# Moving the linear attention levels of one token block ahead of the others

## The edit

Block 0's levels 0 to 5 run in steps 12 to 17 of the sliding-window attention, woven in on PE, with their masks, queries and keys on DVE and POOL; levels 6 and 7 of block 0 follow right behind it. The 24 levels of blocks 1 to 3 run afterwards: eight of them before block 0's output product, and 16 between its single products. Four gate products (`gate_half`) use one bank and are spread over that stretch. The score buffers for blocks 1 to 3 go from three to two. All six crossings run behind the output product of block 0. The diagonals of the gate rows (`diag`) are built ahead of the projections, where they were built in steps 10 and 13 of the attention; the level masks are built earlier by POOL and copied into place; the Silu of block 3's gate moves out of the attention.

```diff
         def gate_projections(s):          # PE, woven into the attention's steps
...
                 elif n < 12:
                     tok_half(C_GG, G_GG, h, (n - 4) // 2, n % 2, NB)
+                else:
+                    first_level(n - 12)
+
+            def first_level(l):
+
+                if l == 0:
+                    pe.wait_ge(proj_out, G_OUT2)
+                    kk, qq = gkT, gqT
+                else:
+                    kk, qq = gk2[:, (l - 1) % 2], gq2[:, (l - 1) % 2]
+                    pe.wait_ge(gq_ready if l < 3 else first_gq, l if l < 3 else l - 2)
+                    pe.wait_ge(gk_ready if l < 3 else first_gk, l if l < 3 else l - 2)
+                if 1 <= l <= MASKED_DVE:
+                    pe.wait_ge(first_masked, l)
+                if l == MASKED_DVE + 1:
+                    pe.wait_ge(first_copied, 1)
+                for h in range(GLA_HEADS):
+                    k, q = part(kk, qq, 0, 0, h)
+                    ins = pe.matmul(first_scores[:, level_place(h), :], k, q, start=True, stop=True)
+                ins.then_inc(first_done, 1)
...
             def plain_tok(c, x, b, ps, beside=None):
                 for k in range(KT):
+                    if beside is not None:
+                        beside(k)
                     ins = pe.matmul(ps, x[:, k, b * P:(b + 1) * P], ...)
...
-            pe.wait_ge(ga_out, NB + 2)
+            first_level(6)
+            level(0)
+            level(1)
+            first_level(7)
+            pe.wait_ge(y_done, S_END)
             group("mixed", 0, 0)
+            pe.wait_ge(first_copied, 2)
+            mixed_values(0)
+            for n in range(2, 6):
+                level(n)
+            gate_half(0, 0)
+            for n in range(6, 8):
+                level(n)
             group("mixed", 0, 1)
+            gate_half(0, 1)
+
+            def beside_first(k):
+                level(8 + k)
+                if k == 5:
+                    gate_half(1, 0)
+
+            def beside_second(k):
+                level(16 + k)
+                if k == 1:
+                    gate_half(1, 1)
+
+            group("out", 0, 0, beside_first)
+            group("out", 0, 1, beside_second)
+            for i in range(4):
+                cross(i)
+            pe.wait_ge(gate_ready, 4)
+            pe.wait_ge(ga_out, 1)
+            mixed_values(1)
             cross(4)
-            pe.wait_ge(ga_out, NB + 4)
-            group("out", 0, 0)
-            group("out", 0, 1)
             cross(5)
-            pe.wait_ge(ga_out, NB + 5)
+            pe.wait_ge(ga_out, 6)
             mixed_values(2)
             mixed_values(3)
...
         # DVE, woven into the attention's steps (ahead of the step's maxima)
-                if r in (14, 15):
+                if r in (13, 14):
                     dve.wait_ge(proj_done, G_OUT2)
-                    queries(r - 14)
-                if r in (10, 13):
-                    i = (r - 10) // 3
-                    for k in range(KT):
-                        at = 16 + 24 * i + k
-                        ins = dve.tensor_scalar(diag[i][:, k * P:(k + 1) * P], ident[:], mod[:, at:at + 1], None, ALU.mult)
-                    ins.then_inc(diag_ready, 1)
+                    queries(r - 13)
+                if r == 13:
+                    dve.wait_ge(level_ready, 1)
+                if r >= 13:
+                    masked_scores(r - 13, 0)
+                if r >= 15:
+                    queries_of_first(r - 13)
+                if r == 17:
+                    queries_of_first(5)
...
             attention(S_SWA, S_END, gate_rows)
+            queries_of_first(6)
+            masked_scores(5, 0)
+            for n in range(MASKED_DVE * (NB - 1)):
+                l, b = n // (NB - 1), n % (NB - 1) + 1
+                if b == 1 and l >= 2:
+                    queries(l)
+                masked_scores(l, b)
+                if n == 3:
+                    mixer_sum(0)
+                if n == 6:
+                    mixer_norm(0)
+            for l in (6, 7, 8):
+                queries(l)
...
             add_mixed(0)
             reciprocal_root(N_PEER, 0)
+            mixer_norm(1)
             mixer_norm(2)
             mixer_norm(3)
...
         # ACT, after the attention
+            evac_late("mixed", 0, range(1))
+            go_square(0)
+            go_root(0)
+            gate_half(0, 0)
+            act.activation(gg[:, NB - 1, :], gg[:, NB - 1, :], ACT.Silu).then_inc(gg_silu, 1)
+            evac_late("mixed", 0, range(1, 2))
+            gate_half(0, 1)
+            last_decays(7, slice(0, TOK))
+            gate_half(1, 0)
+            last_decays(8, slice(0, TOK))
+            for b in range(1, NB):
+                quadrants(6, b)
+            evac_late("out", 0, range(1))
+            gate_half(1, 1)
+            for b in range(1, NB):
+                quadrants(7, b)
+            evac_late("out", 0, range(1, 2))
+            cross(0)
+            cross(1)
+            cross(2)
+            cross(3)
             squares(N_PEER, 0)
             normed(N_PEER, 0)
+            go_square(1)
+            cross(4)
+            cross(5)
+            go_root(1)
             go_square(2)
             go_square(3)
```

More of the change, by code:

```diff
@@ L264, in proj_bank @@
         def proj_bank(g):
+            if g in (late("mixed", 0, 0), late("mixed", 0, 1)):
+                return bank[7 - (g - late("mixed", 0, 0))]
             if G_FF1 + G_ROUND <= g < G_FF1 + G_ROUND + FF_T:
@@ L288, in build, with level_half @@
         diag = [GROW[:], SCR[:, 3072:4096]]
[L291 removed]
+        def level_half(t, l, half, tokens=slice(0, TOK)):
             m = GLA_HALVES[l]
[L294 removed]
+            return t[:, :, tokens].rearrange("p j (g r) -> p j g r", r=2 * m)[:, :, :, half * m:(half + 1) * m]
         def level_place(h):
@@ L300, in build @@
         fade = [atto[:, 2 * i:2 * i + 2, :] for i in range(3)] + [XN[:, 2 * i:2 * i + 2, COLS:D] for i in range(2)]
-        fade += [SCR[:, 1024 * i:1024 * (i + 1)].rearrange("p (j t) -> p j t", j=2) for i in range(3)] + [fade[2]]
+        fade += [area(15360, 1024, b=TOK), fade[0]]
+        fade += [SCR[:, 1024 * i:1024 * (i + 1)].rearrange("p (j t) -> p j t", j=2) for i in range(2)]
+        first_keys = AREA[:, 15360:15872].rearrange("p (a j t) -> p a j t", a=2, j=2)
+        first_go = SCR[:, 2560:3072]
+        FIRST, REST = slice(0, P), slice(P, TOK)
+        built_masks = area(11264, 1024, b=P)
         masked = SCR[:, 2048:4096].rearrange("p (a b) -> p a b", b=COLS)
@@ L581, in _ @@
                 split(c)
-            pool.wait_ge(proj_done, G_OUT2)
-            link(pool.memset(levelmask[:], 1.0))
-            link(pool.tensor_copy(levelmask[:, 0, :], ident[:]))
+            link(pool.memset(built_masks, 1.0))
+            link(pool.tensor_copy(built_masks[:, 0, :], ident[:]))
             for n, m in enumerate(GLA_HALVES[:7]):
-                g = levelmask[:, n + 1, :].rearrange("p (g r) -> p g r", r=2 * m)
+                g = built_masks[:, n + 1, :].rearrange("p (g r) -> p g r", r=2 * m)
                 G = P // (2 * m)
@@ L592, in _, with keys_of_first @@
                 link(pool.affine_select(g, g, [[2 * m, G], [0, 2 * m]], ALU.is_ge, 0.0, m - 1, -1))
-            pool.sem_inc(level_ready, 1)
+            pool.wait_ge(proj_done, G_OUT2)
+            pool.tensor_copy(levelmask[:], built_masks).then_inc(level_ready, 1)
             def keys(l):
-                pool.wait_ge(fade_out, l + 1)
[L598 to L607, removed]
+                pool.wait_ge(fade_out, l + 1 + (l >= 6))
+                if l < 2:
+                    pool.tensor_tensor(gk2[:, l], gkT, fade[l], ALU.mult).then_inc(gk_ready, 1)
+                    return
+                pool.wait_ge(ga_done, (NB - 1) * l)
+                if l < 7:
+                    to, raw, fades = (level_half(t, l, 0, REST) for t in (gk2[:, l % 2], gkT, fade[l]))
+                    pool.tensor_tensor(to, raw, fades, ALU.mult).then_inc(gk_ready, 1)
+                    return
+                pool.tensor_tensor(first_keys[:, l - 7], gkT[:, :, FIRST], fade[l][:, :, FIRST], ALU.mult)
+                cols = slice(2 * P, 3 * P) if l == 7 else slice(P, 2 * P)
+                pool.tensor_tensor(gk2[:, l % 2, :, cols], gkT[:, :, cols], fade[l][:, :, cols], ALU.mult).then_inc(gk_ready, 1)
+            def keys_of_first(l):
+                pool.wait_ge(fade_out, l + 1)
+                pool.wait_ge(first_done, l)
+                to, raw, fades = (level_half(t, l, 0, FIRST) for t in (gk2[:, l % 2], gkT, fade[l]))
+                pool.tensor_tensor(to, raw, fades, ALU.mult).then_inc(first_gk, 1)
+            keys(0)
+            keys(1)
+            for l in range(2, 7):
+                keys_of_first(l)
+            for l in range(2, len(GLA_HALVES)):
                 keys(l)
@@ L914, in _, with last_decays @@
                 evac(G_AV + b, av[:, b, :], width=P, lo=P)
-            def faded(l):
[L917 to L929, removed]
```

(183 more changed lines are left out.)

31 lines of the change are left out of this document (12 added, 19 removed).

## The computation

```python
q, k, v, gates of the second block = split(h @ w_in)
att = sliding_window_attention(q, k, v, sinks)       # 8 heads, window 128
# gated linear attention, 4 heads, key width 64, value width 128
b = cumsum(log_a)                                    # decay of each key channel
att_gla[t, s] = sum_d q[t, d] * k[s, d] * exp(b[t, d] - b[s, d])   for s <= t
go = rms_norm(att_gla @ v) * silu(gg)
x = x + gate1 * (concat([att, go]) @ w_out)
x = x + gate2 * peer_ffn(norm(x))                    # queries, top keys, gathered expert rows
```

## Baseline

| what | value |
|---|---|
| median of 3 runs | 2490.07 us (2488.62 to 2490.22) |
| profiled execution, time / span | 2491.3 us / 2489.4 us |
| PE / PEld busy | 2201.1 us (88%) / 1357.7 us (55%) |
| DVE busy | 1382.9 us (56%) |
| ACT busy | 778.8 us (31%) |
| POOL busy | 811.5 us (33%) |
| HBM traffic over the span | 374 GB/s |

### One profiled run, no edit

How to read it: one execution, slowest core, us unless ns; L and a number is a source line. 1 busy time by engine, 2 the same in 40 slices (tenths; PEclk the granted TensorE clock), 3 DMA queues, 4 the chain that set the end, 5 groups by cost and what they waited for, 6 DMA issues and landing times.

```text
span 2489.4 us, 24202 instructions
## 1 busy us (share of the span) xinstructions
PE 2201.1 (88%) x8270; PEld 1357.7 (55%) x8270; DVE 1382.9 (56%) x3168; ACT 778.8 (31%) x2086; POOL 811.5 (33%) x743
## 2 busy tenths in 40 slices
PE   8999999999999999999988799998777877877776
PEld 6776787788888877766643243443333323333322
DVE  2324311357567344649997654434777657776544
ACT  3135431342011043752221232332333332333322
POOL 5211213130000023213667654553333433333332
PEclk9999999999999999899999999999998999999999
DMA  5996678357877668545899999999999999999997
GB/s 192 302 302 174 184 246 283 106 197 292 298 292 279 209 185 277 167 151 209 333 378 409 414 417 417 417 417 420 406 406 414 416 422 421 406 421 413 422 422 312
DMA packets 154552, 799.67 MB, mean 321 GB/s; under 512 B 15536, under 2 KB 16064, under 8 KB 98880
## 3 DMA queue, kind: packets, MB, share of 16 engines
q0 software_dynamic: 92160, 536.91, 53.0%
q1 hardware_dynamic: 62272, 261.22, 31.5%
HBM read 795.98 MB, written 136.31 MB: 374 GB/s over the span
## 4 chain that ended last, share of the span: by engine, by line
PE 50%; DMA 28%; DVE 11%; ACT 4%; POOL 4%; issue 3%; SPq 0%; DVEq 0%; POOLq 0%; ACTq 0%
DMA weights<-side_by_side,scratch 14%; PE bank L1607 12%; PE bank L1181 9%; PE bank L1183 9%; PE bank L1182 9%; DMA area<-in_peer_v,scratch 9%; DVE weights L2104 4%; PE bank L1293 3%; DMA area<-side_by_side,scratch 3%; PE bank L1228 2%; DMA weights<-in_w_in 1%; POOL weights L625 1%; POOL area L634 1%; PE bank L1353 1%; PE bank L1273 1%
## 5 line engine op out<-in xcount | busy, mean ns | idle before, releaser
L1607 PE MATMUL bank<-area,gain_row 128*128 128x512 f32 x1088 | 516.2, 613 | 130.9 <-ACT gain_row L1033 97.8
L2104 DVE CUSTOM_DVE_ANT_0 weights<-weights,bank 128x1024 f32<-128x1024 f32 x360 | 432.4, 1219 | 296.8 <-DMA weights<-side_by_side,scratch 267.2
L1607 PE MATMUL bank<-weights,gain_row 128*128 128x512 f32 x960 | 464.2, 628 | 94.5 <-ACT gain_row L1033 94.4
L1607 PEld LDWEIGHTS bank<-area,gain_row 128*128 128x128 f32 x1088 | 198.9, 193 | 431.9 <-issue 236.1
L1607 PEld LDWEIGHTS bank<-weights,gain_row 128*128 128x128 f32 x960 | 187.9, 201 | 361.0 <-issue 216.2
L652 POOL DMA_INDIRECT weights<-side_by_side,scratch x240 | 229.2, 955 | 340.7 <-PE bank L1607 328.9
L549 POOL CAST weights_split<-weights 128x2048 fp32r<-128x2048 f32 x25 | 47.3, 1894 | 821.1 <-DMA weights<-in_w_in 495.0
L2104 DVE CUSTOM_DVE_ANT_0 area<-area,bank 128x1024 f32<-128x1024 f32 x144 | 175.0, 1220 | 164.3 <-DMA area<-side_by_side,scratch 163.8
L1033 ACT ACTIVATE gain_row<-ident,scratch 128x128 f32<-128x128 f32 x512 | 188.1, 397 | 247.2 <-PE bank L1607 236.5
L652 POOL DMA_INDIRECT area<-side_by_side,scratch x144 | 142.6, 990 | 255.9 <-PE bank L1607 239.2
L1181 PE MATMUL bank<-h_T_high,weights_split 128*128 128x512 f32 (+1 forms) x544 | 212.1, 390 | 6.3 <-POOL weights_split L550 5.7
(11 more groups left out here) (315 smaller groups left out, 3217.4 us busy)
## 6 DMA issues: line engine op xcount, KB each, us to landing
side_by_side<-in_peer_u SPq DMA_DIRECT2D x64, 1024.0 KB, 12.0
side_by_side<-in_peer_v SPq DMA_DIRECT2D x64, 1024.0 KB, 15.8
weights<-in_w_ff SPq DMA_DIRECT2D x32, 1024.0 KB, 6.0
scratch<-in_w_ada SPq DMA_DIRECT2D x48, 512.0 KB, 6.9
weights<-in_w_in SPq DMA_DIRECT2D x22, 1024.0 KB, 10.3
area<-in_w_pq SPq DMA_DIRECT2D x4, 2048.0 KB, 9.4
weights<-in_w_mk SPq DMA_DIRECT2D x4, 1024.0 KB, 6.5
weights<-in_w_out SPq DMA_DIRECT2D x4, 1024.0 KB, 18.2
```

The costliest lines, as they stand in the source:

```text
L1607: ins = pe.matmul(acc[b][:, cols], wdiag[:, n % 4, :], row[:, cols], start=(r == 0), stop=(r == SLOTS - 1))
L2104: dve.tensor_tensor_reduce(out=row, in0=row, in1=token[b][:], scale=1.0, scalar=0.0, op0=ALU.mult, op1=ALU.add, accum_out=hid[:, r:r + 1]) ...
```

## On the chip

The edit hardly moved the run time (+0.23%).

The changed kernel takes 2497.23 us (median of 20 runs, 2488.68 to 2505.11) against 2490.14 us before (20 runs): the ratio is 1.0023 with a 95% interval of 1.0013 to 1.0034, so it is slower by about 0.23%, clear of the noise. The forecast was 2487 us, 3 us faster.

A forecast was written before the change was run, and what follows sets the result against it. One block's dependencies up to the first query product, not engine totals, were taken to set the end. 10 us gained, 8.5 lost and 1.5 gained gave 3 us faster: 2487 us, range 2478 to 2495.

The forecast's parts named there:

- Block 0's output product starts 13 us after the attention in place of 34.: Block 0's levels and output no longer follow all 32 levels, so its output product starts about 13 us after attention.
- The product with 16 levels woven in takes 25 us in place of 14.: Block 0's output product, with 16 woven levels and two gate products, grows from 14 us to about 25.
- The way from the product to the query grows from 11.7 to 20 us by crossings, values and copies.: Between block 0's output product and first query product, crossings, value products and ScalarE copies lengthen 11.7 us to about 20.
- the 8.5 of its sum: Time given back between block 0's output product and the first query product: 8.5 us lost.
- The last attention steps end 1.5 us earlier, as a diagonal build of 2.69 us leaves them.: Last attention steps lose a 2.69 us build, gain 1 to 2 us DVE work a step, end 1.5 us earlier.
- A shift of the query product passes to the end one to one.: What follows depends on the first query product, so its shift reaches the kernel's end one to one.
- the sum itself: From sliding-window steps to first query product: 10 - 8.5 + 1.5 = 3 us faster, little more than noise.
- The gain up to the end of the output product: Block 0's output product ends about 38 us after the attention, where it was 48: 10 us gained.
- The rival that was named for a slower end: Block 0's masks and queries precede softmax maxima on DVE: five steps stretch 1.5 us each; 2495 us; slower-end chance 0.20.
- its other half: In that slower case, the tail's copies also stand in line behind one another; together 2495 us.

The follow-up runs named there:

- the four runs: On one chip: changed kernel unedited, 2502.80 us; from it, crossings 4 and 5 ahead of the norm, 2493.98; 14 unread products added, 2496.60; levels woven in fours, 2498.63.

## Review

### Why the prediction was wrong

The forecast was 3 us faster; the kernel became 7.1 us slower between the medians (ratio 1.0023, 1.0013 to 1.0034), and 6.6 us in the stretch that the two traces have in common.

**The main cause of the outcome.** Block 0's output product starts 20 us sooner and takes 14.4 us longer with the levels woven in, so 5.4 us are gained up to its end, and 12 us are lost behind it. The change moves five of the six crossings and the value products of block 1 behind that product, into the stretch that leads to the query product, beside the one crossing and the value products of blocks 2 and 3 that were there before. That stretch went from 11.8 to 22.1 us, and the query stage behind it lost another 1.6 us. Of these 12 us, 6.5 (6.1 in a second trace) are a wait with its after-effect, and about 5.5 are the work moved there. The wait comes about so: the copies of the last two crossings stand on ScalarE behind block 0's second norm (two passes of 1.1 us and a table load of 1.28 us), TensorE sits idle for 3.67 us, and the products after that run in part at 1.2 GHz (granted clock 0.81 and 0.82 where it was 1.00). With the copies of those two crossings put ahead of the norm and the two products ahead of block 1's values, and nothing else changed, the way to the query took 17.2 us, the query stage lost nothing, and the kernel took 2493.98 us against 2494.17 us for the kernel before on the same chip (ratio 1.0002, 0.9988 to 1.0015), while the changed kernel took 2502.80 us there.

**Point by point.**

- *Block 0's output product starts 13 us after the attention in place of 34.* It starts 13.9 us after the last output of the attention (1049.44 to 1063.37). This step held.
- *The product with 16 levels woven in takes 25 us in place of 14.* It takes 28.3 us: too small by 3.3 us. (VectorE had 1.3 us of work beside the product before, not quite the none that the forecast read.) The forecast added what the two kinds of product cost apart, 0.87 us a step and 0.58 us a level; alternating they cost 1.05 and 0.65. Woven in fours a step took 0.91 us. The Trainium skill's page TensorEngine Tiling (Array Packing) (Key Properties) says that changing the tiling mode drains TensorE; the levels use 64 rows and the product 128, and the trace agrees so far as the steps go. But woven in fours the whole took the same 28.9 us from its first level on, as TensorE then waited 2.8 us for masks and quadrant copies, and the time stayed at 2498.63 us: this size was wrong, and mending it in that way did not pay.
- *The way from the product to the query grows from 11.7 to 20 us by crossings, values and copies.* It grew to 22.1 us. The mechanism was named and nearly sized. Its price for the value products came from 56 records that stood behind the product before, too; new there were 16. By the forecast's own numbers the loss is 20 - 11.7 = 8.3 us and not the 8.5 of its sum. What it left out is that the wait of 3.67 us also lowers the clock of what follows. With 14 unread products put into the idle time, the wait kept, the same value products took 6.52 and not 7.89 us, the query products 7.38 and not 9.01 us, and the way to the query 20.7 us. So the clock was 3 us of the miss, and it reached past the stretch that the forecast looked at.
- *The last attention steps end 1.5 us earlier, as a diagonal build of 2.69 us leaves them.* From step 12's scores to the last output they took 21.0 us where they took 20.6. The build did leave, but two key products of GpSimd (4.65 us) now run beside VectorE's sums and first queries in steps that the rest of the attention waits for. These are VectorE's rows in the changed kernel, the first and the second of two equal query products:

```profile
1030.01 1.97 DVE L1883 TENSOR_TENSOR row_sum<-row_sum,sink_exp 128x2 f32<-128x2 f32 x1
...
1032.43 2.92 DVE L2019 TENSOR_TENSOR h_T<-area 128x1024 f32<-128x1024 f32 x1
...
1038.23 1.22 DVE L2019 TENSOR_TENSOR h_T<-area 128x1024 f32<-128x1024 f32 x1
```

  and this is GpSimd's row beside them:

```profile
1029.62 4.65 POOL L605 TENSOR_TENSOR h_T<-area 128x1024 f32<-128x1024 f32 x2
```

  A sum over two columns takes 1.97 us and not 0.15, a query product 2.92 us and not 1.22. In the kernel before the same two key products stretched such a sum too, but in the last step, where VectorE then still waited 1.14 us for TensorE:

```profile
1046.20 4.65 POOL L602 TENSOR_TENSOR h_T<-area 128x1024 f32<-128x1024 f32 x2 [0.19 <-POOL level_masks L592]
...
1048.92 1.95 DVE L1814 TENSOR_TENSOR row_sum<-row_sum,sink_exp 128x2 f32<-128x2 f32 x1
```

  The Trainium skill's page SBUF — State Buffer (Who interferes with whom) says that a VectorE instruction with two SBUF inputs contends with a GpSimd one that reads SBUF; the trace agrees. No run took this contention away, so its share of the time is read from the rows alone. The forecast also took the old steps' length as it stood, though they were slowed by the clock: in the kernel before, the granted clock was 0.50 to 0.51 from TensorE's wait of 2.60 us on until 1056.2 us. This is one of its last output products in the attention, with a window around it:

```profile
1046.64 1.97 PE L1293 MATMUL bank<-area,scratch 128*128 128x64 f32 x8 [0.67 <-ACT scratch L799]
```

```profile
1040.00:1050.00 10.00, 8.72 (x37) 6.45 (x36) 7.20 (x21) 6.19 (x17) 9.06 (x14) 0.50 1.03 252
```

  and this the same product in the changed kernel, at full clock:

```profile
1044.79 1.09 PE L1329 MATMUL bank<-area,scratch 128*128 128x64 f32 x8 [0.40 <-ACT scratch L818]
```

  Three such products took 1.97 us each before and 1.08 to 1.10 us after; an estimate from these rows is that the steps gained up to 2.6 us back by it. So the 21.0 us against 20.6 are the net of a build that left, a clock that stood higher in the last steps, and work and contention that came; no run separates them.
- *A shift of the query product passes to the end one to one.* It did: from the output product of blocks 1 to 3 to the end all traces, of the kernel before, the changed one and the four runs, have 1356.4 to 1357.2 us.

The misses add up: 3.3 us in the woven product, 3.0 us by the clock, 1.9 us in the attention, 0.9 us until the product starts, together 9.1 us of the 9.6 between 3 us faster and 6.6 us slower; the rest is the tail itself. The step that failed is the sum itself, in three of its terms. The gain up to the end of the output product, 10 us and 1.5 more in the attention, came as 5.4 us, as the woven product took 28.3 and not 25 us and the attention became 0.4 us longer and not 1.5 shorter. The loss behind it, 8.5 us, came as 12.0 us, and the cost of a lower clock behind a new wait, which the forecast put at nothing, was 3.0 us of that. The prices of a level and of a step of the product came from rows in which TensorE ran one kind of work at full clock (granted clock 1.00), and the forecast put them into an order in which it doesn't. The rival that was named for a slower end (the five attention steps stretched by 1.5 us each) is not what happened in the sum of the steps, 20.6 us before and 21.0 us after, though its other half, copies in line behind one another in the tail, is.

### What to carry to other kernels

When work is moved behind a product to let that product start sooner, look at what now stands between the product and its consumer, and at the order in which the engine that serves both does its work: here two copies behind a norm cost 3.7 us of idle TensorE and then 2.6 to 3.0 us of lower clock, and moving the two copies up gave 6.1 to 6.5 us back from there to the end of the query stage, enough to bring the time to that of the kernel before. Take the durations of mixed streams from mixed rows; those of the parts alone were too low here (1.45 us for a step and a level, and 1.70 us alternating). Compare traces between common events, and not by absolute time, where the stages ahead shift by several us from execution to execution.

### What the runs showed of the hardware

The granted clock fell after an idle time of 3.67 us on TensorE, in both traces of the changed kernel (0.81 and 0.70 over the value products), and in the run with the levels woven in fours after one of 3.19 us (8.14 us for the 56 records). It did not fall by the wait of 2.93 us ahead of the query product where TensorE had been busy before it (7.38 us in the kernel with the copies moved up and in the one with the idle time filled). In the changed kernel's first trace the query products after that same wait ran at 0.82 (9.01 us), and in its second they took 7.38 us: the place where the cost falls differs between executions, and this was not expected. The length of the last wait alone does not decide it: in the attention the clock fell to 0.50 behind a wait of 2.60 us in the kernel before, and in both traces of the changed kernel to 0.56 and 0.51 behind waits of 1.71 and 1.70 us, while with the levels woven in fours it stayed at 1.00 over the 4 us behind the same wait of 1.70 us. The Trainium skill's page TensorE: Matmul & The Clock Gate (What's actually happening) says that the low clock is the default state and that activity releases it; filling the idle time with unread products agrees with that, as the clock stayed at 1.00.
